# Retention input projections as seven block products per pair

**Trace summary.** One profiled execution on the slowest core, in us unless ns is written; L12 is line 12 of the kernel. 1 busy time (PEld: TensorE's weight loads), 2 busy tenths in 40 slices (PEclk: granted clock), 3 DMA queues, 4 the chain that ended last, 5 costly groups with the idle time before them and its releaser, 6 DMA issues.

```text
span 3133.5 us, 54106 instructions
## 1 busy us (share of the span) xinstructions
PE 2976.5 (95%) x22655; PEld 2798.6 (89%) x22655; DVE 2024.7 (65%) x3062; ACT 1248.3 (40%) x1881; POOL 209.2 (7%) x342
## 2 busy tenths in 40 slices
PE   7999998999996999998898899999999999899998
PEld 7898996899996999987798799999989989699998
DVE  4555554868577957767886485857555555585766
ACT  3332332535343634443343153534523333253543
POOL 0102111000000000011011100000021110100000
PEclk9999999999997999998998999999999999899999
DMA  6344443233331333332122323333343433323332
GB/s 154 128 126 158 128 138 115 79 102 103 95 88 41 87 96 101 97 97 59 48 75 87 123 68 102 102 95 101 96 157 120 157 129 112 128 75 99 105 99 63
DMA packets 492948, 323.77 MB, mean 103 GB/s; under 512 B 29723, under 2 KB 469275, under 8 KB 492698
## 3 DMA queue, kind: packets, MB, share of 16 engines
q1 hardware_dynamic: 465906, 230.14, 26.3%
q0 software_dynamic: 26800, 90.18, 8.2%
HBM read 275.90 MB, written 44.82 MB: 102 GB/s over the span
## 4 chain that ended last, share of the span: by engine, by line
PE 88%; DVE 6%; ACT 3%; issue 2%; DMA 0%; POOL 0%; DVEq 0%; SPq 0%; ACTq 0%; POOLq 0%
PE ps L522 46%; PE ps L2728 8%; PE ps L2730 8%; PE ps L2729 8%; PE ps L572 2%; PE ps L2223 2%; PE ps L573 2%; PE ps L574 2%; PE ps L553 2%; PE ps L2355 2%; PE ps L2345 1%; DVE wf L2137 1%; ACT w_h L493 1%; DVE wf L2185 1%; PE ps L2820 1%
## 5 line engine op out<-in xcount | busy, mean ns | idle before, releaser
L522 PE MATMUL ps<-rr,w_h 128*128 128x260 f32 x3968 | 638.4, 283 | 2.2 <-DVE w_l L499 1.1
L499 DVE TENSOR_TENSOR w_l<-w_raw,w_h 128x1024 fp32r<-128x1024 f32 (+2 forms) x312 | 336.7, 1079 | 391.8 <-ACT w_h L493 390.6
L522 PEld LDWEIGHTS ps<-rr,w_h 128*128 128x128 f32 x3968 | 544.0, 189 | 4.1 <-issue 3.0
L493 ACT ACTIVATE w_h<-w_raw 128x1024 fp32r<-128x1024 f32 (+2 forms) x312 | 293.4, 941 | 481.0 <-PE ps L522 443.4
L522 PE MATMUL ps<-x_h,w_h 128*128 128x260 f32 x2016 | 419.7, 290 | 9.0 <-DVE w_l L499 7.5
L522 PE MATMUL ps<-x_h,w_l 128*128 128x260 f32 x2016 | 407.9, 284 | 0.0
L522 PE MATMUL ps<-x_l,w_h 128*128 128x260 f32 x2016 | 407.7, 284 | 0.0
L522 PE MATMUL ps<-rr,w_l 128*128 128x260 f32 x1984 | 400.2, 283 | 0.0
L2728 PE MATMUL ps<-x_h,w_h 128*128 128x260 f32 x1280 | 362.5, 283 | 5.7 <-ACT wf L1229 5.7
L2729 PE MATMUL ps<-x_l,w_h 128*128 128x260 f32 x1280 | 361.5, 282 | 0.0
L2730 PE MATMUL ps<-x_h,w_l 128*128 128x260 f32 x1280 | 361.0, 282 | 0.0
(11 more groups left out here) (330 smaller groups left out, 5070.6 us busy)
## 6 DMA issues: line engine op xcount, KB each, us to landing
w_raw<-in_ffn_w_in SPq DMA_DIRECT2D x176, 512.0 KB, 4.1
w_raw<-in_ret_w_in SPq DMA_DIRECT2D x96, 512.0 KB, 3.9
out<-wf POOLq DMA_DIRECT2D x72, 512.0 KB, 3.3
wf<-in_state_ret POOLq DMA_DIRECT2D x64, 512.0 KB, 5.6
w_raw<-in_ffn_w_out SPq DMA_DIRECT2D x64, 512.0 KB, 4.3
w_raw<-in_ret_w_out SPq DMA_DIRECT2D x64, 256.0 KB, 2.8
w_raw<-in_dsa_w_in SPq DMA_DIRECT2D x27, 512.0 KB, 3.9
w_raw<-in_ffn_w_out SPq DMA_DIRECT2D x32, 384.0 KB, 4.0
```

Source lines behind the costliest of these rows:

```text
L493: C.activation(whole(stage, k, half_of(w_h, n)[:, 0:m]), landed(stage, k, n, m), ACT.Copy).then_inc(S["w_hi"], 1)
L499: V.tensor_tensor(whole(stage, k, half_of(w_l, n)[:, 0:m]), landed(stage, k, n, m), whole(stage, k, half_of(w_h, n)[:, 0:m].bitcast(F32)), ...
L522: mm = M.matmul(ps[:, 2 * (n % 2) + b, 0:HALF], lhs[:, c, :], rhs[:, c, cols], start=(c == 0 and term == 0), stop=(c == cs - 1 and term == 2))
```

**Timings so far.**

| what | value |
|---|---|
| time, median of 3 runs | 3129.19 us (3128.99 to 3132.24) |
| profiled execution, its own time | 3135.14 us |
| its span | 3133.5 us |
| TensorE matmul busy | 2976.5 us (95%), 22655 instructions |
| VectorE busy | 2024.7 us (65%), 3062 instructions |
| ScalarE busy | 1248.3 us (40%), 1881 instructions |
| granted TensorE clock, mean | 0.971 |
| share of the chain of waits on TensorE | 88% |

**Reference program.**

```python
def retention_mixer(x, s0, pos, w_in, norm_g, w_out):
    hk, hv = RET_HEADS * RET_KEY_DIM, RET_HEADS * RET_VAL_DIM     # 4 * 256, 4 * 512
    q, k, v, g = jnp.split(x @ w_in, [hk, 2 * hk, 2 * hk + hv], axis=-1)
    q = rope(q.reshape(b, l, RET_HEADS, RET_KEY_DIM), pos)
    k = rope(k.reshape(b, l, RET_HEADS, RET_KEY_DIM), pos) * (RET_KEY_DIM ** -0.5)
    v = v.reshape(b, l, RET_HEADS, RET_VAL_DIM)
    o, s_fin = retention_chunked(q, k, v, s0)      # att = (q k^T) * decay; o = att v + (q * q_dec) s
    mu, var = jnp.mean(o, -1, keepdims=True), ...
    o = ((o - mu) * lax.rsqrt(var + LN_EPS)).reshape(b, l, hv) * norm_g
    return (jax.nn.silu(g) * o) @ w_out, s_fin
```

**Patch.** A unit's weights and the activations are each cut into blocks of four chunks and 260 columns. Two units together (96 matmuls of 260 columns) become seven products P1 to P7 of 12 matmuls each, with sums of blocks as operands (a Strassen-Winograd scheme). The first four units of the first head of each layer stay as they were, which leaves 44 of 48 pairs. VectorE makes the four sums of weight blocks of each pair and, once per layer, four sums of activations. P1, P6, P7 and P4 are added up in one PSUM bank; after each of them ScalarE copies ("snaps") the bank out, and the next of them waits for that copy. P2 and P5/P3 go to banks 2 and 3, and VectorE combines them with the snapshots. The split weights are now a ring of four blocks of 512 columns, fed up to four events ahead. Attention matmuls that stood between two units of a pair now stand behind the fourth product (mid1) and the fifth (mid2). Tiles of the retention stages are laid over memory of the others; the final-state copy and the mask have other addresses and waits; the feed-forward stages keep three block groups in e_h and e_l and split one group in one piece that was split in two.

```diff
 # TensorE
+                def pair(i, k, mid1=(), mid2=()):
+                    at, q = marks.here(stage, i), k // 2
+                    own = (6 * i + q) % 2
...
+                    if i and k == 6:
+                        pe.wait_ge(*marks.here(stage, i - 1)("z_add", 8))
+                    product(i, k, "P1", own, True)
+                    pe.wait_ge(*at("pd", 3 * q - 2))
+                    product(i, k, "P2", 2, True)
+                    pe.wait_ge(*at("pa", 4 * q + 1))
...
+                    product(i, k, "P6", own, False)
+                    pe.wait_ge(*at("pd", 3 * q))
+                    product(i, k, "P5", 3, True)
+                    for step in mid1:
+                        step()
+                    pe.wait_ge(*at("pa", 4 * q + 2))
+                    product(i, k, "P7", own, False)
+                    for step in mid2:
+                        step()
+                    pe.wait_ge(*at("pa", 4 * q + 3))
+                    product(i, k, "P4", own, False)
+                    pe.wait_ge(*at("pd", 3 * q + 2))
...
+                    product(i, k, "P3", 3, False)
...
                     else:
-                        unit(i, 0)
-                        tail(0)
-                        unit(i, 1)
+                        pair(i, 0, [lambda: turn_outputs(i - 1, 2, ("gate_m", 1))],
+                             [lambda: turn_outputs(i - 1, 3, ("gate_m", 2)), lambda: spread_v(i - 1, 4)])
                         tail(1)
-                    for k in range(2, 6):
-                        unit(i, k)
-                        tail(k)
+                        pair(i, 2, [lambda: read_states(i - 1, 2)], [lambda: spread_v(i - 1, 6)])
+                        tail(3)
+                    pair(i, 4, [lambda: tail(4)], [lambda: keys(0)])
...
-                    unit(i, 6)
-                    values(1, ())
-                    scores(0, ("kn_lo", 2))
-                    scores(1, ("kn_lo", 4))
-                    unit(i, 7)
+                    pair(i, 6, [lambda: values(1, ()), lambda: scores(0, ("kn_lo", 2))], [lambda: scores(1, ("kn_lo", 4))])
 # ScalarE
+                    def pair(k, mid1=(), mid2=()):
...
+                        snap("P1", one[:, 0:HALF], k)
+                        feed()
+                        feed()
+                        snap("P6", two[:, 0:HALF], k + 1)
+                        feed()
+                        feed()
+                        for step in mid1:
+                            step()
+                        snap("P7", two[:, HALF:T], k + 1)
+                        feed()
+                        for step in mid2:
+                            step()
+                        act.wait_ge(*ret_mark("mm", stage, i, k, "P4"))
...
+                        feed()
...
+                        feed()
...
+                        pair(0, [lambda: tail(0)])
+                        tail(1)
+                        qk_hi(0)
+                        pair(2, [lambda: tail(2)])
+                        qk_hi(1)
+                    pair(4)
 # VectorE
+                    def pair(k, mid1=(), mid2=()):
...
+                        feed()
+                        dve.wait_ge(*ret_mark("mm", stage, i, k, "P2"))
+                        combine(one[:, 0:HALF], 2, 1, ALU.add)
+                        feed()
+                        feed()
+                        feed()
+                        for step in mid1:
+                            step()
+                        combine(two[:, HALF:T], 3, 3, ALU.subtract)
+                        feed()
+                        for step in mid2:
+                            step()
+                        feed()
+                        dve.wait_ge(*ret_mark("mm", stage, i, k, "P3"))
+                        combine(two[:, 0:HALF], 3, 2, ALU.subtract)
+                        feed()
...
+                        pair(0, [lambda: tail(0)])
+                        tail(1)
+                        queries()
+                        pair(2, [lambda: tail(2)])
+                        tail(3)
+                        rope(1)
+                        qk_lo(1)
+                    pair(4, [lambda: tail(4)])
```

More of the change, by code:

```diff
@@ L152, with ret_events, freed_at @@
 RET_PLACE = {unit: n for n, unit in enumerate(RET_UNITS)}
+SPLIT_ORDER = ("P1", "P2", "P5", "P6", "P7", "P4", "P3")
+LAST_FEEDS = {14: 1, 15: 2, 16: 1}
+RUN_ORDER = ("P1", "P2", "P6", "P5", "P7", "P4", "P3")
+def ret_events():
+    events, ran, block = [], {}, 0
+    for i, k in RET_UNITS:
+        if i == 0 and k < 4:
+            ran[i, k, None] = len(events)
+            events.append((i, k, None, ((0, 1), (2, 3))[k % 2]))
+        elif k >= 12:
+            if (i, k) == (RH - 1, 16):
+                block = 0
+            ran[i, k, None] = len(events)
+            events.append((i, k, None, (block % 4,)))
+            block += 1
+        elif k % 2 == 0:
+            for n, name in enumerate(SPLIT_ORDER):
+                ran[i, k, name] = len(events) - n + RUN_ORDER.index(name)
+                events.append((i, k, name, (block % 4,)))
+                block += 1
+    return events, ran
+RET_EVENTS, RAN_AT = ret_events()
+SPLIT_AT = {event[:3]: n for n, event in enumerate(RET_EVENTS)}
+def freed_at(slots, before):
+    last = {}
+    for event in RET_EVENTS[:before]:
+        for slot in event[3]:
+            last[slot] = RAN_AT[event[:3]] + 1
+    return max(last[slot] for slot in slots)
 class Marks:
@@ L234 @@
 LATE = ("P4", "P3")
[L237 removed]
+BLOCK = dict(P1=0, P2=1, P4=2, P3=3)
+EXTRA = dict(P5=0, P7=1, P6=2)
+REGION = 16512 + 4 * 22480
 POOL_OPS = [9, 20, 33, 41]
@@ L331, in trunk @@
         gate_h, gate_l = view(rr, 11360, VC, T), view(rr, 4160, VC, T)
[L332 to L335, removed]
+        raw, q_f, k_f, sg = view(rf, 0, 4, T), view(rf, 2080, 2, T), view(rf, 3120, 2, T), view(rf, 4160, 4, T)
+        mask = sg[:, 3, 0:SEQ]
+        st = st_t[:].rearrange("p (r d e) -> p r d e", r=4, d=KC)
+        sf = view(sf_t, 0, KC, RV)
+        sr = s_tmp[:].rearrange("p (s c t) -> p s c t", s=4, c=4)
+        ret_h, ret_l = ([view(part, j * 4 * HALF, 4, HALF) for j in range(3)] + [whole_x[:, 0:4, HALF:T]]
+                        for part, whole_x in ((sr_h, x_h), (sr_l, x_l)))
         am = q_f
@@ L851, in ret, with feed, sum_hi @@
             def ret(stage):
-                at0 = marks.here(stage)
+                at0, pre = marks.here(stage), marks.here("pre" + stage[3:])
                 act.wait_ge(*at0("x_lo", 0))
                 act.wait_ge(*at0("x_hi", 0))
+                fed = iter(range(2, len(RET_EVENTS)))
+                def feed():
+                    feed_hi(act, stage, next(fed))
+                def sum_hi(j):
+                    act.wait_ge(*pre("ss", j))
+                    C.activation(ret_h[j - 1], sr[:, j - 1], ACT.Copy).then_inc(S["ss_hi"], 1)
+                for j in (2, 1, 3):
+                    sum_hi(j)
+                act.wait_ge(*pre("ss", 4))
                 C.activation(x[:], x[:], ACT.Copy, scale=ALPHA).then_inc(S["xs"], 1)
@@ L872, in raw_v @@
[L872 to L878, removed]
+                        C.activation(halves(raw[:, k]), acc[k % 2], ACT.Copy,
+                                     scale=1.0 if k < 2 else RK ** -0.5).then_inc(S["pa"], 2)
@@ new lines, in room, with snap @@
+                    def room(k):
+                        last = marks.here(stage, i - 1)
+                        if k < 4:
+                            return [last("ot", k + 1)] if i else []
+                        if k < 8:
+                            return [at("rope", 8 if k >= 6 else 4)]
+                        return ([last("gate_lo", 5)] if i else []) + ([at("att_m", 4)] if k >= 10 else [])
+                    def pair(k, mid1=(), mid2=()):
+                        one, two = (raw[:, k % 4 + u] if k < 8 else sg[:, k - 8 + u] for u in range(2))
+                        even = 6 * i + k // 2
+                        scale = RK ** -0.5 if k == 2 else 1.0
+                        def snap(name, dst, unit):
+                            act.wait_ge(*ret_mark("mm", stage, i, k, name))
+                            for mark in room(unit):
+                                act.wait_ge(*mark)
+                            C.activation(dst, ps[:, even % 2, 0:HALF], ACT.Copy, scale=scale).then_inc(S["pa"], 1)
+                        snap("P1", one[:, 0:HALF], k)
[11 more added lines that the diff above has]
+                        act.wait_ge(*ret_mark("mm", stage, i, k, "P4"))
+                        if k < 8:
+                            C.activation(one[:, HALF:T], ps[:, even % 2, 0:HALF], ACT.Copy, scale=scale).then_inc(S["pa"], 1)
+                        else:
+                            C.activation(one[:, HALF:T], ps[:, even % 2, 0:HALF], ACT.Silu).then_inc(S["pa"], 1)
+                        feed()
+                        if k >= 8:
+                            act.wait_ge(*at("pd", 3 * (k // 2) + 1))
```

(132 more changed lines are left out.)

301 lines of the change are left out of this document (157 added, 144 removed).

**Effect.** New time over old: 1.0407, so slower.

| what | before | after |
|---|---|---|
| time, median | 3129.41 us (4 runs) | 3258.18 us (4 runs, 3253.61 to 3260.08) |
| ratio | 1 | 1.0407, 95% interval 1.0389 to 1.0425 |
| profiled execution, span | 3133.5 us | 3251.8 us |
| TensorE busy / not busy in the span | 2976.5 / 157.0 us | 2967.3 / 284.5 us |
| VectorE, ScalarE busy | 2024.7, 1248.3 us | 2295.5, 1370.0 us |

The kernel is 129 us slower. The two profiled executions differ by 118 us (3133.5 to 3251.8), since that of the kernel before is among its slowest and that of the changed one is its fastest; what follows splits up these 118 us.

A forecast was written before the change was run, and what follows sets the result against it. TensorE was taken to bound the retention stages, so only its work and new waits counted: 3129 - 62 + 90 = 3157 us, lowered to 3152 for possible overlap; range 3095 to 3182, slower 0.64, faster 0.27.

The forecast's parts named there:

- Twelve matmuls less in 44 pairs, 62 us: Retention stages: 84 instead of 96 matmuls of 260 columns per pair, 0.12 us each, remove 62 us.
- The snapshots behind the rope: Retention pairs: P6 waits for ScalarE's snapshot behind q and k copies awaiting the rope; some 4 and 5 us idle.
- The sum of the waits, 90 us: Retention layers: new TensorE waits of 13 us in each of six heads, about 6 in each of two first heads.
- that idle time costs only itself: Retention stages: waits were counted only as idle time, 90 us in sum, with no term for the clock.
- So only TensorE work and new waits of TensorE count: Retention stages: TensorE ends last, busy for all of two 120 us windows, so nothing else was counted.
- The downward correction, from 3157 to 3152: Whole kernel: the sum was lowered since part of the waits may overlap work counted late.
- More VectorE work fits into its idle time: Retention pairs: about 5 us more VectorE work per pair, by 0.69 us per 512 columns, claimed to fit its idle time.

**Why the prediction was right in direction and wrong in size.**

Forecast were 3152 us (3095 to 3182); the kernel went from 3129.41 to 3258.18 us. The main cause is that TensorE stands still 127.5 us longer, all of it in the retention layers, 110.0 us of it in 28 waits for ScalarE's snapshot of the accumulation bank, which stands in ScalarE's order behind copies that wait for VectorE. With only the copies of q and k moved behind the fifth block, the kernel took 3175.15 us instead of 3258.18. The second part is that in or right behind most of these waits TensorE's clock falls to half, and the matmuls that follow are slow: with matmuls that nobody reads put into the waits it took 3214.43 us, though it did 792 matmuls more.

**Twelve matmuls less in 44 pairs, 62 us: right.** TensorE runs 528 matmuls less, and at full clock 24 of them still take 2.88 us, so 63 us of work are gone (12 x 0.12 x 44). They do not show in the busy time (2976.5 to 2967.3 us). Matmuls at half clock put 44 us back, and breaks some 10: the trace has 211 stretches in which TensorE is idle where there were 149, and before each the last matmul adds 0.16 us that another would have overlapped (0.28 - 0.12), an estimate.

**The snapshots behind the rope, the right mechanism.** The forecast counted, in each head but a layer's first, some 4 us of idle time ahead of the third block (P6) of pair 2, 5 us ahead of that of pair 4, 2.7 us ahead of the sixth (P4) of pair 0, and 1.4 us for an output sum ahead of pair 6 and a new state in pair 2. The trace has 3.56, 6.09 and 3.00 us in the third head; the output sum costs 0.84 us, and the wait for a new state is 0.51 us but stands behind pair 10.

**The sum of the waits, 90 us: too small.** It is 127.5 us. From pair 6 of one such head to pair 4 of the next it is 16.3 us of waits (0.84, 2.30, 0.51, 3.00, 3.56 and 6.09), not 13: the 2.3 us ahead of the third block of pair 8 were missed, where the snapshot stands behind attention copies and a state scaling of 1.13 us. The first heads have one wait of 7.4 us and that one of 2.3 us among others, some 12 us instead of 6.

**The failed step: that idle time costs only itself.** It is the second term that failed, beside the waits counted too small. "So only TensorE work and new waits of TensorE count" put the clock at nothing, without a reason. In windows of 120 us in which TensorE never waited the kernel before had it at 1.00; but its own trace also has waits, of 4.3 and 2.8 us at the end of the first retention layer, and there the clock fell (third column from the end; the second is TensorE's busy time):

```profile
510.00:520.00 10.00, 4.99 (x29) 3.55 (x29) 5.65 (x9) 5.79 (x7) 1.50 (x3) 0.93 0.50 189
520.00:530.00 10.00, 6.95 (x20) 1.46 (x17) 6.36 (x11) 1.23 (x2) 2.93 (x5) 0.67 0.54 207
```

The clock of the retention layers went from 0.99 and 0.97 to 0.94 and 0.93, and the run with filled waits prices it at 44 us. The spans of the profiled executions give the whole sum: forecast were 28 us (90 - 62), measured 118 (127.5 - 9.2), and of the 90 between them 37 are waits and 53 busy time, 44 of these the clock and the rest about what the breaks add.

**The downward correction, from 3157 to 3152, had no row behind it,** and went the wrong way.

**"More VectorE work fits into its idle time": wrong, though not the main cause.** Without the sums of weights the changed kernel took 3226.56 us, 32 less, in one run. And with those chains of copies moved out of the way (q, k, a gate copy, three state scalings), the same cut was worth 41 us (3167.92 to 3126.73). The added work is 6.2 us of VectorE per pair (2024.7 to 2295.5 us for 44 pairs), near the 5 us that were forecast; what was wrong is that it fits. VectorE is busy 71% on average, but it is late at the points where a block of weights, a new state or a combined bank is due.

**Where the gain of 63 us went:** into waits, in each order tried. With the copies of q and k, a gate copy and three state scalings moved behind the snapshots the kernel still took 3167.92 us, 39 more than before, because the weights, states and combined banks that VectorE owes now came too late.

**What to carry to other kernels.**

Before trading matmuls for copies and sums, follow for each new wait of TensorE what stands ahead of its releaser on that engine, and what that in turn waits for; a copy of 0.4 us cost 6.1 us here. Price an idle stretch of TensorE twice, once as time and once as the slower matmuls behind it: here the second part was 44 us beside 127. Look in the trace of the kernel before for what the clock does behind waits that are already there. When such chains are moved, expect the next late result of the same engine to take their place: moving only two copies gave 83 us, moving all the rest 7.

**What the runs showed of the hardware.**

The granted clock did not only fall in the wait of 6 us ahead of the third block of pair 4. In the changed kernel the windows that hold a wait of 2.3 us (first row) and waits of 3.0 and 3.9 us (third row) show it below 1 too:

```profile
364.00:400.00 36.00, 33.34 (x241) 31.52 (x242) 27.82 (x53) 21.89 (x44) 0.00 (x0) 0.95 0.20 60
400.00:430.00 30.00, 29.42 (x183) 24.02 (x182) 23.64 (x41) 10.05 (x21) 10.63 (x17) 1.00 0.45 157
430.00:460.00 30.00, 23.10 (x138) 17.98 (x135) 22.32 (x37) 13.63 (x22) 2.89 (x4) 0.89 0.38 124
```

The stretch with only a wait of 0.6 us keeps 1.00. Over the whole trace, the mean clock of the 5 us behind a wait for a snapshot is between 0.50 and 0.71 for 26 of the 28 waits (2.3 to 7.4 us), and 1.00 for two of 2.3 us, at 93 and 2329 us. The length of a wait alone does not decide it: in the kernel before, TensorE stood still for 5.1 us from 19.9 us on and the clock stayed at 1.00, while in the kernel with all chains moved one wait of 1.4 us (at 270 us) had 0.66 behind it and others of 1.4 us had 1.00. And matmuls whose result nobody reads, put into such waits, made the kernel 44 us faster without shortening any chain.
